# A decoder step's 299 panels: the 544 tokens cut 288 + 256 in place of 272 + 272

## The chip, the core and the metric

The kernel runs on one core of one Trainium2 chip. The metric is the device time of one execution in microseconds (us). The time before is the median of three runs. One further execution was recorded by the hardware profiler; its page and its trace are what the argument rests on.

## What is computed

One inference step of a small decoder: 544 tokens (a prompt of 512 and 8 samples of 4) pass two layers, each with a feed-forward block, a mixer and a second feed-forward block, and a final norm. Everything is float32. Cut to the part that the change touches:

```python
def swiglu(x, w_gate, w_up, w_down):            # D = 1024, D_FF = 2816
    return (jax.nn.silu(x @ w_gate) * (x @ w_up)) @ w_down

for l in range(2):
    x = x + 0.5 * swiglu(rms_norm(x, ffn1_norm[l]), *ffn1[l])
    x = x + mixer(rms_norm(x, mix_norm[l]))     # l = 0: window attention and a gated MLP
    x = x + 0.5 * swiglu(rms_norm(x, ffn2_norm[l]), *ffn2[l])   # l = 1: short convolution and latent attention
y = rms_norm(x, final_norm)

# both mixers: one projection in, small per-head work, one projection out
p = h @ w_in
out = concatenate([a, b], -1) @ w_out
```

Prompt and sample tokens share every weight, so the program lays them side by side as 544 columns.

## The kernel before

**Data.** Features lie on the 128 partitions and tokens along the row: `x` is `[128, 8, 544]`, eight tiles of 128 features. A matmul therefore has 128 x 128 weights as its stationary operand and a run of token columns as its moving operand.

**Exact products from three.** A float32 product is made from three matmuls of the rounded type `fp32r`. Every weight panel is split by ScalarE into `w_hi` (the rounded value, `split_hi`, L1210) and by VectorE into `w_lo` (the rest, `split_lo`, L1533). The activations are split the same way into `hx_hi`/`hx_lo` (input of a block), `hid_hi`/`hid_lo` (hidden layer), `mix_hi`/`mix_lo` (mixer output) and `cq_hi`/`cq_lo` (latent queries). Of the four products hi x hi, hi x lo and lo x hi are summed.

**A panel** is one 128-column strip of a weight matrix: K tiles of 128 x 128, with K = 8, 11 (second matrix of a feed-forward block, hidden halves of 1408) or 6 (latent queries). The function `panel` (L632) runs over its K tiles. For each tile it issues three pairs of matmuls at L646: both token halves for hi x hi, both for hi x lo, both for lo x hi. A half is 272 columns (`TH`, L21). In sum there are 299 panels with 2568 tiles, so 15408 matmuls. Every one of them loads its 128 x 128 weights again (a LDWEIGHTS, in the profile "PEld").

**Accumulators.** PSUM has 8 banks of 512 float32 columns. Panel n uses slot n % 2, which is banks 0 and 1 or banks 2 and 3; the first half is summed in columns 0 to 271 of the first of them, the second half in columns 0 to 271 of the second (`acc_of`, L419). The readers see an accumulator as two runs of 272 and view their SBUF operands the same way with `halves` (L415).

**Order and overlap.** SyncE loads raw panels two ahead. ScalarE and VectorE split panel n + 2 once panel n has released its buffers (`panel_done`); TensorE starts panel n when `w_lo_done` says that its weights are split and `acc_read` that panel n - 2 has been read out. VectorE reads the accumulators: `gate` (L1611) and `up` (L1614) times the norm, and the sum into `x` (L1561, `add_to_x`). Statistics of the norms are plain float32 matmuls (`stats`, L665) of two times 272 columns in banks 4 and 5.

**The output projections** are begun before their input is whole: `even_out_begin` and `even_out_end` (L876, L883), and `out_begin` and `mixer_out` in the odd layer, run some tiles for the first half of the tokens alone (`token_halves=(0,)`), and for the second half alone later.

```python
for w, r, one in ((hi, rhs_hi, 0), (hi, rhs_lo, 1), (lo, rhs_hi, 2)):
    for a in token_halves:
        last = pe.matmul(acc[slot][0:m, a, 0:TH], w, r[:, t, a * TH:(a + 1) * TH], ...)
```

Of the kernel before, what the change touches and what calls it, by code (L numbers as in the profile page):

```python
# [20 lines left out]
TH = T // 2  # L21
DT = D // P
# [74 lines left out]
def decoder_step(nc, d):  # L97
    ctx = ExitStack()
    with ctx:
# [21 lines left out]
        hid_hi = place("hid_hi", [P, FT, T], F32R)  # L121
        hid_lo = place("hid_lo", [P, FT, T], F32R)
# [31 lines left out]
        mix_hi = put("mix_hi", [P, DT, T], F32R)  # L154
        mix_lo = put("mix_lo", [P, DT, T], F32R)
# [43 lines left out]
        prob_t = [at(f"prob_t{s}", PROB_T, F32, mix_lo.manual_sbuf_range[0] + GROUP * size([P, T]) + s * size(PROB_T))  # L199
# [17 lines left out]
        cq_hi = put("cq_hi", [P, QT, T], F32R)  # L217
        cq_lo = put("cq_lo", [P, QT, T], F32R)
# [48 lines left out]
        for s, t in enumerate((mix_hi, mix_lo)):  # L267
            vals[s] = at(f"vals{s}", VALS, F32, t.manual_sbuf_range[0] + (CT + 2) * size([P, T]))
# [20 lines left out]
        acc = [ps[:, 2 * s:2 * s + 2, :] for s in range(2)]  # L289
# [129 lines left out]
        def acc_of(slot, rows=P):  # L419
            return acc[slot][0:rows, :, 0:TH]  # L420

# [209 lines left out]
        def _(pe):  # L631
            def panel(n, slot, rhs_hi, rhs_lo, tiles, wait_input=None, m=P, begin=True, end=True, token_halves=(0, 1), stop=None, first=False):  # L632
# [39 lines left out]
            def ffn(start, f, norm):  # L672
                for c in range(CHUNKS):
                    n0 = start + c * (2 * FT + DT)
                    done = (f * CHUNKS + c) * FT
                    i0 = 0
                    if c == 0:
                        def split_input(t):
                            if f == 0 and t == 0:
                                pe.wait_ge(first_lo, 1)  # L680
                            if f == 0 and t == DT // 2:
                                pe.wait_ge(w_lo_done, 1)
                            pe.wait_ge(hx_done, DT * norm + t + 1)
                        panel(n0, n0 % 2, hx_hi, hx_lo, range(DT), split_input, first=(f == 0))
                        if f:
                            stats(sumsq_steps(norm))
                        panel(n0 + 1, (n0 + 1) % 2, hx_hi, hx_lo, range(DT))
                        if f == 0:
                            panel(2, 0, hx_hi, hx_lo, range(DT // 2), end=False)
                            pe.wait_ge(consts_landed, CONSTS)  # L690
                            stats(0)
                            panel(2, 0, hx_hi, hx_lo, range(DT // 2, DT), begin=False)
                            panel(3, 1, hx_hi, hx_lo, range(DT))
                        i0 = 1 if f else 2
                    with pe.Fori(i0, FT) as i:
                        for s in range(2):
                            panel(n0 + 2 * i + s, (n0 + s) % 2, hx_hi, hx_lo, range(DT))
# [6 lines left out]
                    panel(n1, n1 % 2, hid_hi, hid_lo, range(FT), hidden)  # L704
                    panel(n1 + 1, (n1 + 1) % 2, hid_hi, hid_lo, range(FT))
                    with pe.Fori(1, DT // 2) as i:
                        for s in range(2):
                            panel(n1 + 2 * i + s, (n1 + s) % 2, hid_hi, hid_lo, range(FT))

            def mixer_out_begin(start, tiles, pieces, which=(0, 1)):  # L710

                pe.wait_ge(mix_done, pieces)
                for t in which:
                    panel(start + t, (start + t) % 2, mix_hi, mix_lo, tiles, end=False)

            def mixer_out(start, early, late, pieces, token_halves=(0, 1)):

                pe.wait_ge(mix_done, pieces)
                for t in range(2):
                    panel(start + t, (start + t) % 2, mix_hi, mix_lo, late, begin=False, token_halves=token_halves)  # L720
                for t in range(2, DT):
                    panel(start + t, (start + t) % 2, mix_hi, mix_lo, early + late)
# [153 lines left out]
            def even_out_begin(t):  # L876

                n = EVEN_OUT + t
                pe.wait_ge(mix_done, even_piece("gate", 2) + 1)
                panel(n, n % 2, mix_hi, mix_lo, SGU_TILES[:3], end=False)  # L880
                panel(n, n % 2, mix_hi, mix_lo, SWA_TILES, begin=False, end=False, token_halves=(0,))

            def even_out_end(t):  # L883
# [3 lines left out]
                for a in range(2):  # L887
                    panel(n, n % 2, mix_hi, mix_lo, SGU_TILES[3:], begin=False, end=False, token_halves=(a,), stop=(a == 0))
                panel(n, n % 2, mix_hi, mix_lo, SWA_TILES, begin=False, token_halves=(1,))

            def even():
                def split_input(t):
                    pe.wait_ge(hx_done, DT + t + 1)
                for t in range(EVEN_IN):
                    n = S_EVEN + t
                    k = t - FIRST_UNIT
                    if k < 0:
                        panel(n, n % 2, hx_hi, hx_lo, range(DT), split_input if t == 0 else None)
                    else:
                        panel(n, n % 2, hx_hi, hx_lo, range(DT // 2), end=False)  # L900
# [3 lines left out]
                        panel(n, n % 2, hx_hi, hx_lo, range(DT // 2, DT), begin=False)  # L904
# [36 lines left out]
                for t in range(2, DT):  # L941
                    panel(EVEN_OUT + t, (EVEN_OUT + t) % 2, mix_hi, mix_lo, SGU_TILES + SWA_TILES)
# [162 lines left out]
            def out_begin(t):  # L1105
# [3 lines left out]
                panel(n, n % 2, mix_hi, mix_lo, CONV_TILES, end=False)  # L1109
                panel(n, n % 2, mix_hi, mix_lo, MLA_TILES, begin=False, end=False, token_halves=(0,), stop=True)  # L1110
# [38 lines left out]
            def odd():  # L1149
                def split_input(t):  # L1150
                    pe.wait_ge(hx_done, 4 * DT + t + 1)
                for t in range(ODD_IN):
                    n = S_ODD + t
                    panel(n, n % 2, hx_hi, hx_lo, range(DT), split_input if t == 0 else None)
# [5 lines left out]
                for h in range(HEADS):  # L1160
# [4 lines left out]
                    panel(n, n % 2, cq_hi, cq_lo, range(QT), split_cq if h == 0 else None)  # L1165
# [38 lines left out]
        def _(act):  # L1204
# [25 lines left out]
            def first_tiles():  # L1230
# [7 lines left out]
                act.activation(halves(gate[:]), acc_of(0), ACT.Copy).then_inc(acc_read, 1)  # L1238
# [4 lines left out]
                act.activation(halves(up[:]), acc_of(1), ACT.Copy).then_inc(acc_read, 1)  # L1243
# [277 lines left out]
        def _(dve):  # L1521
# [46 lines left out]
            def first_tiles():  # L1568
# [23 lines left out]
                dve.tensor_tensor(halves(gate[:]), acc_of(0), halves(rinv[:]), ALU.mult).then_inc(acc_read, 1)  # L1592
# [3 lines left out]
                dve.tensor_tensor(halves(up[:]), acc_of(1), halves(rinv[:]), ALU.mult).then_inc(acc_read, 1)  # L1596
# [7 lines left out]
            def ffn(start, f, norm):  # L1604
                for c in range(CHUNKS):
# [3 lines left out]
                    def tile(i, cols):  # L1609
                        dve.wait_ge(panel_done, n0 + 2 * i + 1)  # L1610
                        dve.tensor_tensor(halves(gate[:]), acc_of(n0 % 2), halves(rinv[:]), ALU.mult).then_inc(acc_read, 1)  # L1611
                        split_lo(n0 + 2 * i + 2, n0 % 2, cols)
                        dve.wait_ge(panel_done, n0 + 2 * i + 2)
                        dve.tensor_tensor(halves(up[:]), acc_of((n0 + 1) % 2), halves(rinv[:]), ALU.mult).then_inc(acc_read, 1)  # L1614
# [318 lines left out]
            def odd():  # L1933
# [40 lines left out]
                for h in range(HEADS):  # L1974
# [9 lines left out]
                    dve.tensor_tensor(halves(qf[0:QK, h, :]), acc_of(n % 2, QK), halves(gate[0:QK, :]), ALU.mult)  # L1984
                    dve.tensor_tensor(halves(silu[NOPE:QK, :]), ps[QK:P, 2 * (n % 2):2 * (n % 2) + 2, 0:TH], halves(sin[QK:P, :]), ALU.mult)\
# [355 lines left out]
```

## Time and profile before

| | |
|---|---|
| median of three runs | 2168.84 us (2167.95 to 2171.72) |
| profiled execution: span, from its first to its last instruction | 2169.2 us |
| profiled execution: own time | the span; the page gives no other |
| TensorE busy with matmuls | 2121.6 us (98%), 16662 of them |
| LDWEIGHTS | 2040.0 us (94%), 16662 |
| VectorE busy | 1028.8 us (47%) |
| ScalarE busy | 690.9 us (32%) |
| GpSimd busy | 274.7 us (13%) |
| mean DMA rate | 101 GB/s |

A busy time of TensorE sums pipelined matmuls whose ends are modelled, so the duration of one (289 ns) is no measure of what it costs in a stream; the distance from one start to the next is. That distance comes from a stretch without waits, divided by its matmuls. The mean granted clock of TensorE was 0.990 of full speed.

### The profile page before, as it was taken

To read this page: it belongs to the slowest core of one execution; us is meant where nothing else is said; L and a number is where in the kernel's file an instruction comes from. 1 tells how busy PE (TensorE), PEld (TensorE's weight loads), DVE (VectorE), ACT (ScalarE), POOL (GpSimd) and SP (SyncE) were. 2 spreads that over 40 slices of the span, in tenths; PEclk is the share of its full clock that TensorE was granted. 3 is DMA by queue.
4 is the path that set the end of the run, shared out by engine and by line. 5 is a ranking of instruction groups with operands and counts; after the bars stand their busy time and mean duration, and the time that the engine had idled before them with its cause. 6 is when DMAs were issued, how large, how long until landed. Compare 5 with 4: busy or idle time off the path is not lost.

```text
span 2169.2 us, 41417 instructions
## 1 busy us (share of the span) xinstructions
PE 2121.6 (98%) x16662; PEld 2040.0 (94%) x16662; DVE 1028.8 (47%) x1300; ACT 690.9 (32%) x908; POOL 274.7 (13%) x290
## 2 busy tenths in 40 slices
PE   9999999999999999999999999999988899999997
PEld 8999999997999999999999999999844799999997
DVE  6442444567654324455442444656835364424443
ACT  5221222237254212224441222222334244412221
POOL 0000111300310000021000001403145320000012
PEclk9999999999999999999999999999999999999999
DMA  3222432222132222222222222322589322222221
GB/s 143 87 96 79 131 108 94 91 69 73 69 107 89 91 83 88 89 93 71 86 102 83 78 90 96 112 91 83 153 236 267 117 85 87 102 82 78 87 100 68
DMA packets 68710, 218.65 MB, mean 101 GB/s; under 512 B 10186, under 2 KB 22645, under 8 KB 68544
## 3 DMA queue, kind: packets, MB, share of 16 engines
q1 hardware_dynamic: 58864, 191.00, 26.2%
q0 software_dynamic: 9184, 24.80, 4.1%
q10 hardware_dynamic: 576, 1.67, 0.2%
q8 instruction: 58, 0.95, 0.2%
q14 instruction: 28, 0.23, 0.0%
HBM read 212.67 MB, written 5.78 MB: 101 GB/s over the span
## 4 chain that ended last, share of the span: by engine, by line
PE 92%; DVE 3%; ACT 1%; DMA 1%; issue 1%; SPq 1%; DVEq 0%; ACTq 0%
PE ps L646 87%; PE ps L1067 1%; DVE rinv L1543 1%; DMA keys<-pool_kt 1%; DVE w_lo L1533 1%; PE ps L1094 1%; SPq L523 0%; PE ps L999 0%; ACT prob L1311 0%; DMA x<-xT 0%; PE ps L974 0%; PE ps L665 0%; PE ps L949 0%; PE ps L986 0%; PE ps L960 0%
## 5 line engine op out<-in xcount | busy, mean ns | idle before, releaser
L1210 ACT ACTIVATE w_hi<-raw 128x1024 fp32r<-128x1024 f32 (+2 forms) x298 | 334.8, 1124 | 1181.4 <-PE ps L646 1173.4
L646 PE MATMUL ps<-hx_hi,w_hi 128*128 128x272 f32 x3376 | 702.6, 289 | 5.1 <-DVE w_lo L1533 2.9
L646 PE MATMUL ps<-hx_hi,w_lo 128*128 128x272 f32 x3376 | 699.5, 289 | 0.0
L646 PE MATMUL ps<-hx_lo,w_hi 128*128 128x272 f32 x3376 | 696.9, 288 | 0.0
L646 PEld LDWEIGHTS ps<-hx_hi,w_hi 128*128 128x128 f32 x3376 | 531.8, 188 | 9.9 <-issue 5.8
L646 PEld LDWEIGHTS ps<-hx_lo,w_hi 128*128 128x128 f32 x3376 | 531.5, 189 | 0.0
L646 PEld LDWEIGHTS ps<-hx_hi,w_lo 128*128 128x128 f32 x3376 | 527.8, 189 | 0.0
L1533 DVE TENSOR_TENSOR w_lo<-raw,w_hi 128x1024 fp32r<-128x1024 f32 (+2 forms) x298 | 421.1, 1413 | 97.0 <-ACT w_hi L1210 96.7
L646 PE MATMUL ps<-hid_hi,w_hi 128*128 128x272 f32 x1408 | 291.1, 288 | 0.0
L646 PE MATMUL ps<-hid_lo,w_hi 128*128 128x272 f32 x1408 | 290.9, 288 | 0.0
L646 PE MATMUL ps<-hid_hi,w_lo 128*128 128x272 f32 x1408 | 290.8, 288 | 0.0
L646 PEld LDWEIGHTS ps<-hid_hi,w_hi 128*128 128x128 f32 x1408 | 220.0, 188 | 0.5 <-issue 0.5
L646 PEld LDWEIGHTS ps<-hid_lo,w_hi 128*128 128x128 f32 x1408 | 220.2, 188 | 0.0
L646 PEld LDWEIGHTS ps<-hid_hi,w_lo 128*128 128x128 f32 x1408 | 220.1, 188 | 0.0
L1561 DVE SCALAR_TENSOR_TENSOR x<-ps,x 128x544 f32 (+1 forms) x80 | 57.9, 724 | 319.0 <-PE ps L646 319.0
L1614 DVE TENSOR_TENSOR up<-ps,rinv 128x544 f32<-128x544 f32 x86 | 62.3, 725 | 287.8 <-PE ps L646 287.8
L1611 DVE TENSOR_TENSOR gate<-ps,rinv 128x544 f32<-128x544 f32 x86 | 62.3, 725 | 229.2 <-PE ps L646 228.5
L2072 POOL TENSOR_TENSOR sumsq<-x 128x544 f32<-128x544 f32 x6 | 6.6, 1092 | 1094.7 <-DVE x L1561 1094.7
L2077 POOL TENSOR_TENSOR sumsq<-sumsq,square 128x544 f32<-128x544 f32 x47 | 110.2, 2344 | 3.7
L548 POOL DMA_DIRECT2D vals<-pool_v x128 | 69.4, 542 | 86.5 <-issue 40.8
L1554 DVE SCALAR_TENSOR_TENSOR hx_lo<-x,gains,hx_hi 128x544 fp32r<-128x544 f32 (+1 forms) x48 | 74.8, 1568 | 2.5 <-ACT hx_hi L1227 2.5
L1268 ACT ACTIVATE hid_hi<-prod 128x544 f32 (+1 forms) x86 | 56.8, 660 | 47.0 <-DVE prod L1617 45.8
(315 smaller groups left out, 1516.5 us busy)
## 6 DMA issues: line engine op xcount, KB each, us to landing
raw<-gu SPq DMA_DIRECT2D x175, 512.0 KB, 3.2
raw<-down SPq DMA_DIRECT2D x64, 704.0 KB, 4.0
keys<-pool_kt SPq DMA_DIRECT2D x128, 144.0 KB, 4.5
vals<-pool_v POOLq DMA_DIRECT2D x128, 128.0 KB, 4.7
raw<-odd_in SPq DMA_DIRECT2D x21, 512.0 KB, 3.2
raw<-even_in SPq DMA_DIRECT2D x14, 512.0 KB, 3.2
raw<-even_out SPq DMA_DIRECT2D x8, 512.0 KB, 3.2
raw<-odd_out SPq DMA_DIRECT2D x8, 512.0 KB, 3.9
```

Source lines behind the costliest of these rows:

```text
L548: eng.dma_start(vals[home][:, b], d["pool_v"][bass.ds(page, 1)].rearrange("a p c -> (a p) c"))\
L646: last = pe.matmul(acc[slot][0:m, a, 0:TH], w, r[:, t, a * TH:(a + 1) * TH], start=(begin and t == tiles[0] and one == 0), stop=((end if s ...
L1067: last = pe.matmul(ps[q:q + NS, 5, :], qa[0:QK, j, g * GB + b, :], keys[u % K_SLOTS][:, :, j, :], start=(j == 0), stop=(j == 2))
L1094: pe.matmul(ps[q:q + NS, 7, 0:KV_LORA], p_st[:, k, q:q + NS], vals[VAL_HOME[u]][:, b, :], start=(k == 0), stop=(k == 3)).then_inc(valued[b ...
L1210: act.activation(w_hi[slot][:, 0:cols], raw[slot][:, 0:cols], ACT.Copy).then_inc(w_hi_done, 1)
L1268: act.activation(tile_of(hid_hi, i), prod[:], ACT.Copy).then_inc(hid_hi_done, 1)
L1533: dve.tensor_tensor(w_lo[slot][:, 0:cols], raw[slot][:, 0:cols], w_hi[slot][:, 0:cols].bitcast(F32), ALU.subtract).then_inc(w_lo_done, 1)
L1554: dve.scalar_tensor_tensor(out=tile_of(hx_lo, m), in0=tile_of(x, m), scalar=gains[:, norm, bass.ds(m, 1)], in1=tile_of(hx_hi, m).bitcast(F ...
L1561: dve.scalar_tensor_tensor(out=xm, in0=acc_of(slot), scalar=factor, in1=xm, op0=ALU.mult, op1=ALU.add)\
L1611: dve.tensor_tensor(halves(gate[:]), acc_of(n0 % 2), halves(rinv[:]), ALU.mult).then_inc(acc_read, 1)
L1614: dve.tensor_tensor(halves(up[:]), acc_of((n0 + 1) % 2), halves(rinv[:]), ALU.mult).then_inc(acc_read, 1)
L2077: pool.tensor_tensor(sumsq[:], sumsq[:], square[:], ALU.add).then_inc(sumsq_step, 1)
```

## The change

Each panel's 544 tokens are cut after column 288 in place of 272, so that the first matmul of a pair has 288 columns and the second 256. The two parts of an accumulator are put against the border between its two banks: the first in columns 224 to 511 of the first bank, the second in columns 0 to 255 of the second. So an accumulator is one run of 544 columns, and its readers take it, and their SBUF operands, as one run. Hi and lo parts of an activation become one tensor `[128, 2, K, 544]` with the same addresses as the two before. Counts and order of instructions stay as they are on every engine. The `stats` matmuls keep 272 + 272.

```diff
+SPLIT = 288
...
-        hx_hi = place("hx_hi", [P, DT, T], F32R)
-        hx_lo = place("hx_lo", [P, DT, T], F32R)
+        hx = place("hx", [P, 2, DT, T], F32R)
+        hx_hi, hx_lo = hx[:, 0], hx[:, 1]
...
-        acc = [ps[:, 2 * s:2 * s + 2, :] for s in range(2)]
+        BANK = 512
...
-        def acc_of(slot, rows=P):
-            return acc[slot][0:rows, :, 0:TH]
+        def acc_of(slot, rows=P, split=SPLIT):
+
+            at0 = 2 * slot * BANK + BANK - split
+            return ps_flat[rows if isinstance(rows, slice) else slice(0, rows), at0:at0 + T]
...
-                    for w, r, one in ((hi, rhs_hi, 0), (hi, rhs_lo, 1), (lo, rhs_hi, 2)):
-                        for a in token_halves:
-                            last = pe.matmul(acc[slot][0:m, a, 0:TH], w, r[:, t, a * TH:(a + 1) * TH],
-                                             start=(begin and t == tiles[0] and one == 0),
-                                             stop=((end if stop is None else stop) and t == tiles[-1] and one == 2))
+                    opens = begin and t == tiles[0]
+                    closes = (end if stop is None else stop) and t == tiles[-1]
+                    for a in token_halves:
+                        c0, c1 = (0, split) if a == 0 else (split, T)
+                        out = acc_of(slot, m, split)[:, c0:c1]
+                        pe.matmul(out, hi, rhs[:, 0, t, c0:c1], start=opens, stop=False)
+                    for a in token_halves:
+                        c0, c1 = (0, split) if a == 0 else (split, T)
+                        pe.matmul(acc_of(slot, m, split)[:, c0:c1], hi, rhs[:, 1, t, c0:c1], start=False, stop=False)
+                    for a in token_halves:
+                        c0, c1 = (0, split) if a == 0 else (split, T)
+                        last = pe.matmul(acc_of(slot, m, split)[:, c0:c1], lo, rhs[:, 0, t, c0:c1], start=False, stop=closes)
...
             def scaled(n, out, by, rows=P):
...
-                dve.tensor_tensor(halves(out), acc_of(n % 2, rows), halves(by), ALU.mult).then_inc(acc_read, 1)
+                dve.tensor_tensor(out, acc_of(n % 2, rows), by, ALU.mult).then_inc(acc_read, 1)
...
-            def add_to_x(n, slot, m, factor):
+            def add_to_x(n, slot, m, factor, split=SPLIT):
...
-                xm = halves(tile_of(x, m))
-                dve.scalar_tensor_tensor(out=xm, in0=acc_of(slot), scalar=factor, in1=xm, op0=ALU.mult, op1=ALU.add)\
+                xm = tile_of(x, m)
+                dve.scalar_tensor_tensor(out=xm, in0=acc_of(slot, split=split), scalar=factor, in1=xm, op0=ALU.mult, op1=ALU.add)\
```

`mix`, `hid` and `cq` are joined as `hx` is, and the other readers of an accumulator lose their `halves` in the same way.

## Rows read from the trace of the kernel before

**Rows 1.** The profile's page: span, and busy time, share and instructions of each engine.

```profile
span 2169.2 us, 41417 instructions
PE 2121.6 (98%) x16662; PEld 2040.0 (94%) x16662; DVE 1028.8 (47%) x1300; ACT 690.9 (32%) x908; POOL 274.7 (13%) x290
```

**Rows 2.** The page's chain that ended last: shares of the span by engine.

```profile
PE 92%; DVE 3%; ACT 1%; DMA 1%; issue 1%; SPq 1%; DVEq 0%; ACTq 0%
```

**Rows 3.** Groups by form, TensorE, L646: count, busy us, mean ns, idle before.

```profile
L646 PE MATMUL ps<-hx_hi,w_hi 128*128 128x272 f32 x3376 | 702.6, 289 | 5.1 <-DVE w_lo L1533 2.9 <-DVE hx_lo L1554 2.2
L646 PE MATMUL ps<-hid_hi,w_hi 128*128 128x272 f32 x1408 | 291.1, 288 | 0.0
L646 PE MATMUL ps<-mix_hi,w_hi 128*128 128x272 f32 x256 | 57.4, 294 | 3.8 <-DVE mix_lo L1566 2.1 <-DVE w_lo L1533 1.7
L646 PE MATMUL ps<-cq_hi,w_hi 128*128 128x272 f32 x96 | 20.3, 292 | 0.4 <-DVE w_lo L1533 0.4
```

**Rows 4.** The chain in order of time: start us, us, line and count of instructions.

```profile
144.63 270.59 PE ps L646 x2160
...
609.26 391.79 PE ps L646 x3120
...
1768.16 385.73 PE ps L646 x3072
```

**Rows 5.** Windows, TensorE: us, busy and count, granted clock, DMA share, GB/s.

```profile
250.00:300.00 50.00, 50.00 (x401) 1.00 0.47 137
429.00:432.00 3.00, 3.00 (x15) 0.50 0.02 5
```

**Rows 6.** Timeline, 428.5 to 430 us: start us, us, engine, line, operation, count.

```profile
428.68 0.65 PE L646 MATMUL ps<-hx_lo,w_hi 128*128 128x272 f32 x2
...
429.13 0.66 PE L646 MATMUL ps<-hx_hi,w_lo 128*128 128x272 f32 x2
...
429.58 0.66 PE L646 MATMUL ps<-hx_hi,w_hi 128*128 128x272 f32 x2
```

**Rows 7.** Timeline, plain float32 matmuls of 272 and of 512 columns.

```profile
415.06 1.08 PE L665 MATMUL ps<-sumsq,ones 128*128 128x272 f32 x4
...
1570.94 2.31 PE L960 MATMUL ps<-w_uv,ckv 128*128 128x512 f32 x5
```

**Rows 8.** Lines L665 and L960: count, duration ns minimum/median/maximum, first and last start.

```profile
L665 PE MATMUL ps<-sumsq,ones x36: 391/392/393, 25.5 to 2154.4; 128*128 128x272 f32 x36
...
L960 PE MATMUL ps<-w_uv,ckv x16: 592/592/697, 1570.1 to 1583.0; 128*128 128x512 f32 x16
```

**Rows 9.** Timeline, 522.6 to 523.9 us, weight loads alone.

```profile
522.68 0.97 PEld L754 LDWEIGHTS ps<-sgu_w,v_ln 128*128 128x128 f32 x8
```

**Rows 10.** Lines L646 and L754: count, duration ns minimum/median/maximum.

```profile
L646 PEld LDWEIGHTS ps<-hid_hi,w_hi x1408: 186/188/189, 144.6 to 2153.0; 128*128 128x128 f32 x176
...
L754 PEld LDWEIGHTS ps<-sgu_w,v_ln x32: 186/192/338, 522.7 to 543.1; 128*128 128x128 f32 x32
```

**Rows 11.** Groups by form, VectorE: reading PSUM as two runs, and SBUF as one.

```profile
L1617 DVE TENSOR_TENSOR prod<-up,silu 128x544 f32<-128x544 f32 x86 | 62.4, 725 | 9.0
L1614 DVE TENSOR_TENSOR up<-ps,rinv 128x544 f32<-128x544 f32 x86 | 62.3, 725 | 287.8 <-PE ps L646 287.8
```

**Rows 12.** Chain in order of time around the odd layer's output projection.

```profile
1695.38 4.72 PE ps L646 x36
1700.54 4.53 PE ps L646 x36
...
1712.13 3.10 PE ps L646 x12
1715.31 1.07 ACT w_hi L1210
1716.40 1.84 DVE w_lo L1533
```

More of the change, by code:

```diff
@@ L153, in decoder_step @@
         put = region(region_hid, end_hid)
-        mix_hi = put("mix_hi", [P, DT, T], F32R)
-        mix_lo = put("mix_lo", [P, DT, T], F32R)
+        mix = put("mix", [P, 2, DT, T], F32R)
+        mix_hi, mix_lo = mix[:, 0], mix[:, 1]
+        mix_base = [region_hid + s * size([P, DT, T]) for s in range(2)]
         spare = region_hid + 2 * size([P, DT, T])
@@ L631, in _, with panel @@
         def _(pe):
-            def panel(n, slot, rhs_hi, rhs_lo, tiles, wait_input=None, m=P, begin=True, end=True, token_halves=(0, 1), stop=None, first=False):
+            def panel(n, slot, rhs, tiles, wait_input=None, m=P, begin=True, end=True, token_halves=(0, 1), stop=None, first=False, split=SPLIT):
                 if begin:
@@ L696, in ffn @@
                         for s in range(2):
-                            panel(n0 + 2 * i + s, (n0 + s) % 2, hx_hi, hx_lo, range(DT))
+                            panel(n0 + 2 * i + s, (n0 + s) % 2, hx, range(DT))
                     if f == 0 and c == 0:
@@ L713, in mixer_out_begin @@
                 for t in which:
-                    panel(start + t, (start + t) % 2, mix_hi, mix_lo, tiles, end=False)
+                    panel(start + t, (start + t) % 2, mix, tiles, end=False)
             def mixer_out(start, early, late, pieces, token_halves=(0, 1)):
@@ L879, in even_out_begin @@
                 pe.wait_ge(mix_done, even_piece("gate", 2) + 1)
-                panel(n, n % 2, mix_hi, mix_lo, SGU_TILES[:3], end=False)
-                panel(n, n % 2, mix_hi, mix_lo, SWA_TILES, begin=False, end=False, token_halves=(0,))
+                panel(n, n % 2, mix, SGU_TILES[:3], end=False)
+                panel(n, n % 2, mix, SWA_TILES, begin=False, end=False, token_halves=(0,))
             def even_out_end(t):
@@ L897, in even @@
                     if k < 0:
-                        panel(n, n % 2, hx_hi, hx_lo, range(DT), split_input if t == 0 else None)
+                        panel(n, n % 2, hx, range(DT), split_input if t == 0 else None)
                     else:
-                        panel(n, n % 2, hx_hi, hx_lo, range(DT // 2), end=False)
+                        panel(n, n % 2, hx, range(DT // 2), end=False)
                         unit_score(k)
@@ L903, in even @@
                             unit_values(k - 2)
-                        panel(n, n % 2, hx_hi, hx_lo, range(DT // 2, DT), begin=False)
+                        panel(n, n % 2, hx, range(DT // 2, DT), begin=False)
                         if k >= 1:
@@ L941, in even @@
                 for t in range(2, DT):
-                    panel(EVEN_OUT + t, (EVEN_OUT + t) % 2, mix_hi, mix_lo, SGU_TILES + SWA_TILES)
+                    panel(EVEN_OUT + t, (EVEN_OUT + t) % 2, mix, SGU_TILES + SWA_TILES)
             def nope_keys(p):
@@ L1108, in out_begin @@
                 pe.wait_ge(mix_done, MLA_PIECE + HEADS)
-                panel(n, n % 2, mix_hi, mix_lo, CONV_TILES, end=False)
-                panel(n, n % 2, mix_hi, mix_lo, MLA_TILES, begin=False, end=False, token_halves=(0,), stop=True)
+                panel(n, n % 2, mix, CONV_TILES, end=False)
+                panel(n, n % 2, mix, MLA_TILES, begin=False, end=False, token_halves=(0,), stop=True)
             def attend():
@@ L1153, in odd @@
                     n = S_ODD + t
-                    panel(n, n % 2, hx_hi, hx_lo, range(DT), split_input if t == 0 else None)
+                    panel(n, n % 2, hx, range(DT), split_input if t == 0 else None)
                     if t == 0:
@@ L1164, in split_cq @@
                         pe.wait_ge(cq_done, t + 1)
-                    panel(n, n % 2, cq_hi, cq_lo, range(QT), split_cq if h == 0 else None)
+                    panel(n, n % 2, cq, range(QT), split_cq if h == 0 else None)
                     if h == 0:
@@ L1237, in first_tiles @@
                 act.wait_ge(panel_done, 1)
-                act.activation(halves(gate[:]), acc_of(0), ACT.Copy).then_inc(acc_read, 1)
+                act.activation(gate[:], acc_of(0), ACT.Copy).then_inc(acc_read, 1)
                 split_hi(2, 0, DT * P)
@@ L1591, in first_tiles @@
                 dve.wait_ge(panel_done, 3)
[L1592 removed]
+                dve.tensor_tensor(gate[:], acc_of(0), rinv[:], ALU.mult).then_inc(acc_read, 1)
                 dve.wait_ge(hid_hi_done, 1)
```

50 lines of the change are left out of this document (25 added, 25 removed).

## The prediction

> **What bounds the kernel.** I read the page first: TensorE is busy for 98% of the span, VectorE for 47%, ScalarE for 32% [rows 1]. Busy matmuls overlap, so that alone proves little; the chain that ended last says it better, 92% of it is TensorE [rows 2]. In order of time this chain is a few long stretches in which nothing but L646 runs [rows 4]. The line is the matmul of `panel`. Its groups hold 3376, 1408, 256 and 96 matmuls, each times three (hi x hi, hi x lo, lo x hi; one of the three is shown): 15408 matmuls, or **7704 pairs** [rows 3]. The idle time ahead of them is under 10 us in all. So the change is worth what it does to the time of one pair, times 7704. Everything else is cover.
>
> **What a matmul costs in the stream.** The duration of 289 ns in the groups overlaps the next one and is no price. The chain gives it: 270.59 us for 2160 matmuls is 125.3 ns each; 391.79 for 3120 and 385.73 for 3072 are both 125.6 [rows 4]. The first stretch has inputs of eight tiles (`hx`) alone, the other two also `hid`. The granted clock there is the full one, 2.4 GHz [rows 5]. 272 columns at one per cycle are 113.3 ns, so each matmul has an **excess e(272) = 12.0 ns**, and a pair takes 250.6 ns. 7704 pairs are 1931 us, 89% of the span.
>
> Three comparisons show what this excess is not.
> - At the lower level, 1.2 GHz [rows 5], two pairs of the same matmuls take 0.90 us, 225 ns a matmul [rows 6]; 272 columns at 1.2 GHz are 226.7. The excess is gone, to the 0.01 us that the rows resolve. The array does not round 272 up to a next multiple of 32: 288 columns would have taken 240.
> - Plain float32 matmuls of 272 columns, at the full clock, start (1.08 - 0.39) / 3 = 0.23 us apart, and those of 512 columns (2.31 - 0.59) / 4 = 0.43 [rows 7, 8]. That is two cycles a column (226.7 and 426.7) and some 2 to 3 ns, the same at both widths. With columns coming at half the rate there is again hardly an excess, and none that sees the width or an uneven end.
> - Eight weight loads follow each other in 0.97 us, the last one taking 0.19, so one each 0.11 us [rows 9, 10]. The load inside the panels shows 188 ns as those do 192 [rows 10]. So a load needs some 111 ns, not 125, and it isn't slower beside fp32r columns. It doesn't set the pace.
>
> What is left: at the full rate the columns don't come quite as fast as the array could take them, by 12 ns in 113.
>
> **The change, part by part.**
>
> *Widths.* A pair goes from 2 x (113.3 + 12.0) to 120.0 + e(288) + 106.7 + e(256). The columns are 544 either way, 226.7 ns. The pair changes by e(288) + e(256) - 24.0. No row has an fp32r matmul of another width, so I bound it. If e is a fixed charge per matmul, or grows in proportion to the columns, or any mix, the change is **0**. Lowest: both excesses fall to the 2.3 of the plain ones, -19.4 ns a pair, -149 us. Highest: the short matmul stays at 125.3 and the long one keeps its 12.0, +6.7 ns a pair, +51 us. I take 0, since both nearest rows (plain, 272 and 512) have an excess that is the same at two widths. Term: 0 us, with the ends kept for the rivals.
>
> *Place of the streams.* The second half's first column was 1088 bytes behind the first's and is now 1152 behind; in PSUM the first half begins at column 224 and no longer at 0. What places can do, with equal widths, is seen between the stretches: 125.3 against 125.6 ns, where a third or so of the matmuls differ in their tensor [rows 4], so up to 3 x 0.3 = 0.9 ns for such a one, 1.8 a pair, 14 us of either sign. I take 0, as nothing says which sign.
>
> *Readers.* VectorE takes 725 ns to read an accumulator as two runs, and 725 for an operation on SBUF as one run [rows 11]; one run across the border should be 725 too. If it were 60 ns dearer or cheaper, nothing would move: VectorE waits 287.8 us in front of L1614 alone for TensorE, 3.3 us each time [rows 11]. If that cover were gone, 172 reads of `gate` and `up` would cost 10 us.
>
> *Ends.* A panel now ends in a matmul of 256 columns, so its readers start 6.7 ns earlier. That helps only where TensorE then waits for them, some 25 places: -0.2 us. In the odd layer's output projection, 24 first halves alone (within the 36s) [rows 12] get 6.7 ns longer, +0.16 us, and 12 second halves get shorter, in a piece that by its 3.10 us runs mostly at the lower clock, -0.16. Together nothing.
>
> **Sum.** 2169.2 - 0.2 = 2169.0 us for the profiled execution. It lies 0.4 us over the median of the runs, so I predict **2169**.
>
> **Rivals.**
>
> *R1, pieces of 128 bytes.* 272 columns are 8.5 pieces of 32 columns. Each half touches 9, a pair 18; after the change 9 + 8 = 17. If the excess of 24.0 ns a pair goes with pieces touched, it falls by 1/18, 1.3 ns, or 10 us: 2159. For it: the excess appears only at the full rate of columns, as if it came from fetching them. Against: plain matmuls of 8.5 pieces show nothing. The Trainium skill, SBUF - State Buffer, Specifications, speaks of lines of 16 bytes with a penalty for each new one; both cuts fall on such lines and a pair crosses 136 of them either way, so by that page the sum stays 2169.
>
> *R2, whole steps.* If at the full rate a matmul is paid by whole steps of 32 columns, 272 already costs as 288: the long one stays at 125.3 and the short one takes 112.0. -13.3 ns a pair, -103 us: 2066. Against it stand the low clock and the plain matmuls, which show no step. For it: the 12.0 lies above the 6.7 that rounding would add, so it has room.
>
> *R3, the short matmul doesn't cover its weight load.* This is the slower side. Each matmul loads weights while its predecessor runs. With fixed excess, a 256-column matmul takes 106.7 + 12.0 = 118.7 ns. If load and hand-over take longer than that in this stream, the short one waits while the long one gives nothing back. It decides from 118.7 on; at today's 125.3 it is the upper end, +51 us: 2220; halfway, 122, it is +25: 2195. Against it: 111 ns for a load in a row of eight. For it: those ran beside columns at half the rate. The Trainium skill, TensorE: Matmul & The Clock Gate, LDWEIGHTS, gives columns over 1.2, which for 128 columns is 106.7 ns, just the bare time of 256 columns. By that figure the load stays covered and the sum stays 2169; the row's 0.11 us agrees with it within its resolution.
>
> *R4, place.* The new starts are worse ones: +14 us, 2183. For and against: only the 0.3 ns between stretches.
>
> *R5, it doesn't do what it says.* Counts, addresses of tensors and order are as before, and the matmuls read 288 and 256 in the program. I give it nothing of its own.
>
> **Chances.** No change 0.44, with a range of its own from 2165 to 2173. R1 and a lucky placement 0.21. R2 0.11. R3 0.14, a third of it over 2195. R4 0.10. A measurement of this kernel tells about 0.2% (4.3 us, 0.56 ns a pair) from no change. So faster 0.32, same 0.44, slower 0.24. The range leaves out R2 and the upper part of R3, 0.17 or so: 2148 to 2193.
>
> **What would show it.** The first stretch of the chain again has 2160 matmuls of L646 in 270.6 us. In the timeline starts alternate 132.0 and 118.7 ns. R1 shows 269.2 us for the stretch, R2 256.2, R3 up to 277.8 with equal distances near 125 behind the short matmuls, or 132 and 125; R4 272.5. LDWEIGHTS stay at 188 ns, and reads of accumulators at 725. I am wrong if that stretch is off by more than 0.6 us, and wrong in the cover if waits of TensorE at L646 for VectorE grow by more than a few us.

## The result: 0.46% faster, by the `hx` panels and not by the `hid` panels

The changed kernel takes 2156.77 us in the median of six runs (2155.48 to 2158.99); the kernel before, run beside it, 2167.43 (2163.34 to 2171.72). The ratio is 0.9954, interval 0.9942 to 0.9965, so about 10 us less.

The page of the changed kernel, in the order of [rows 1, 2]: span, busy times, the chain by engine. L646 is now L652, L655 and L658, one line for each of the three products.

```profile
span 2155.1 us, 41426 instructions
...
PE 2105.9 (98%) x16662; PEld 2024.7 (94%) x16662; DVE 1028.8 (48%) x1300; ACT 691.0 (32%) x908; POOL 274.4 (13%) x290
...
PE 92%; DVE 4%; ACT 1%; DMA 1%; issue 1%; SPq 1%; DVEq 0%; ACTq 0%
PE ps L655 29%; PE ps L652 29%; PE ps L658 29%; PE ps L1077 1%; DVE rinv L1553 1%; DMA keys<-pool_kt 1%; DVE w_lo L1543 1%; PE ps L1104 1%; SPq L527 0%; PE ps L1009 0%; ACT prob L1321 0%; DMA x<-xT 0%; PE ps L984 0%; PE ps L675 0%; PE ps L959 0%
```

The kernel is bound as before, and only the length of its stream shrank. VectorE's groups answer [rows 11]: reading an accumulator as one run is worth a nanosecond at most.

```profile
L1627 DVE TENSOR_TENSOR prod<-up,silu 128x544 f32<-128x544 f32 x86 | 62.4, 725 | 9.0
...
L1624 DVE TENSOR_TENSOR up<-ps,rinv 128x544 f32<-128x544 f32 x86 | 62.3, 724 | 282.3 <-PE ps L658 282.3
```

Where the time went shows in windows of a feed-forward block (columns: window, length, busy and count of matmuls, clock, DMA share, GB/s). The first window of each kernel holds `hx` panels, the second `hid` panels. A window also counts the two or three matmuls in progress at its start, as they last 289 ns and start 125 apart. Before:

```profile
1010.00:1120.00 110.00, 110.00 (x881) 1.00 0.26 92
1130.00:1190.00 60.00, 60.00 (x482) 1.00 0.23 78
```

After:

```profile
1002.00:1112.00 110.00, 110.00 (x890) 1.00 0.27 92
1122.00:1182.00 60.00, 60.00 (x479) 1.00 0.24 80
```

More `hx` matmuls fit into the same time, and in this stretch fewer `hid` matmuls. Exact figures come from the trace's start stamps, in ns: the mean distance from one matmul's start to the next, over all of a kind, without the few above 160 ns, where something waits.

| ns from start to start | first of a pair | second | pair |
|---|---|---|---|
| before, hx | 125.3 | 125.3 | 250.6 |
| before, hid | 125.5 | 125.5 | 250.9 |
| after, hx | 130.6 (288 columns) | 117.4 (256) | 248.0 |
| after, hid | 134.3 (288) | 117.2 (256) | 251.5 |

`mix` and `cq` panels went with `hx` (130.9 + 117.4 and 130.7 + 117.3). The excess over columns at 2.4 GHz, 12.0 ns at 272 columns, became 10.6 for 288 columns and 10.7 for 256 in `hx`, and 14.3 and 10.5 in `hid`. In sum 5592 pairs times -2.6 and 2112 times +0.6 are -14.5 + 1.3 = -13 us. The profiled spans differ by 14.1, the medians by 10 to 11.

The 250.9 of `hid` before is a mean of two prices. In the long stretches from 144 and from 1008 us [rows 4 show the first] a `hid` pair took 250.1 ns in almost every panel, in those from 609 and from 1768 us 251.7. The instructions are the same, `hid` stands at the same addresses, and each of the two weight buffers serves every second panel. (Each kernel has one profiled execution.) The windows above lie in the stretch from 1008 us. In the one from 1768 us, before and then after, there is no such difference:

```profile
1890.00:1950.00 60.00, 60.00 (x479) 1.00 0.23 78
```

```profile
1878.00:1938.00 60.00, 60.00 (x479) 1.00 0.24 79
```

After the change all `hid` panels are at 251.5. So `hid` lost 1.4 ns a pair in two stretches and gained 0.2 in the other two. No experiment varied what picks between the two prices, and that stays open.

So there were two questions: what made `hx` pairs cheaper, and why `hid` pairs didn't follow.

### The profile page after: what moved, and what is told of

Its sections match the earlier page's. It is cut to its first block, busy times and chain, and to the rows that moved or that the text cites. A ratio compares the mean times of both kernels' runs of the same rounds, so it can differ in the third digit from the quotient of the medians.

```text
span 2155.1 us, 41426 instructions
## 1 busy us (share of the span) xinstructions
PE 2105.9 (98%) x16662; PEld 2024.7 (94%) x16662; DVE 1028.8 (48%) x1300; ACT 691.0 (32%) x908; POOL 274.4 (13%) x290
## 4 chain that ended last, share of the span: by engine, by line
PE 92%; DVE 4%; ACT 1%; DMA 1%; issue 1%; SPq 1%; DVEq 0%; ACTq 0%
PE ps L655 29%; PE ps L652 29%; PE ps L658 29%; PE ps L1077 1%; DVE rinv L1553 1%; DMA keys<-pool_kt 1%; DVE w_lo L1543 1%; PE ps L1104 1%; SPq L527 0%; PE ps L1009 0%; ACT prob L1321 0%; DMA x<-xT 0%; PE ps L984 0%; PE ps L675 0%; PE ps L959 0%
## 5 line engine op out<-in xcount | busy, mean ns | idle before, releaser
L652 PE MATMUL ps<-hx,w_hi 128*128 128x288 f32 (+1 forms) x3376 | 692.7, 286 | 5.8 <-DVE w_lo L1543 3.1
L655 PE MATMUL ps<-hx,w_hi 128*128 128x288 f32 (+1 forms) x3376 | 695.4, 287 | 0.0
L658 PE MATMUL ps<-hx,w_lo 128*128 128x288 f32 (+1 forms) x3376 | 692.6, 286 | 0.0
L652 PEld LDWEIGHTS ps<-hx,w_hi 128*128 128x128 f32 x3376 | 516.4, 188 | 10.9 <-issue 6.5
L658 PEld LDWEIGHTS ps<-hx,w_lo 128*128 128x128 f32 x3376 | 516.2, 188 | 0.0
L655 PEld LDWEIGHTS ps<-hx,w_hi 128*128 128x128 f32 x3376 | 514.6, 188 | 0.0
L655 PE MATMUL ps<-hid,w_hi 128*128 128x288 f32 (+1 forms) x1408 | 292.2, 289 | 0.0
L658 PE MATMUL ps<-hid,w_lo 128*128 128x288 f32 (+1 forms) x1408 | 291.7, 288 | 0.0
L652 PE MATMUL ps<-hid,w_hi 128*128 128x288 f32 (+1 forms) x1408 | 291.5, 288 | 0.0
L652 PEld LDWEIGHTS ps<-hid,w_hi 128*128 128x128 f32 x1408 | 215.2, 188 | 0.5 <-issue 0.5
L658 PEld LDWEIGHTS ps<-hid,w_lo 128*128 128x128 f32 x1408 | 215.3, 188 | 0.0
L655 PEld LDWEIGHTS ps<-hid,w_hi 128*128 128x128 f32 x1408 | 214.9, 188 | 0.0
L1564 DVE SCALAR_TENSOR_TENSOR hx<-x,gains,hx 128x544 fp32r<-128x544 f32 (+1 forms) x48 | 74.9, 1571 | 2.6 <-ACT hx L1237 2.6
L1278 ACT ACTIVATE hid<-prod 128x544 f32 (+1 forms) x86 | 56.9, 662 | 47.1 <-DVE prod L1627 46.1
```

Source lines behind the costliest of these rows:

```text
L652: pe.matmul(out, hi, rhs[:, 0, t, c0:c1], start=opens, stop=False)
L655: pe.matmul(acc_of(slot, m, split)[:, c0:c1], hi, rhs[:, 1, t, c0:c1], start=False, stop=False)
L658: last = pe.matmul(acc_of(slot, m, split)[:, c0:c1], lo, rhs[:, 0, t, c0:c1], start=False, stop=closes)
L1278: act.activation(tile_of(hid_hi, i), prod[:], ACT.Copy).then_inc(hid_hi_done, 1)
L1564: dve.scalar_tensor_tensor(out=tile_of(hx_lo, m), in0=tile_of(x, m), scalar=gains[:, norm, bass.ds(m, 1)], in1=tile_of(hx_hi, m).bitcast(F ...
```

## The experiments

For each kernel run in full I give the pair distances by the same count, and the ratio to the kernel before.

| kernel | hx pair | hid pair | median us | ratio (interval) |
|---|---|---|---|---|
| the change | 248.0 | 251.5 | 2156.77 | 0.9954 (0.9942 to 0.9965) |
| cut272_border | 250.6 | 250.5 | 2167.52 | 0.9997 (0.9988 to 1.0006) |
| cut256 | 249.5 | 251.4 | 2164.26 | 0.9985 (0.9974 to 0.9996) |
| cut280 | 254.1 | 250.7 | 2186.95 | 1.0091 (1.0068 to 1.0114) |
| hid_gap128 | 247.9 | 248.9 | 2155.07 | 0.9947 (0.9932 to 0.9962) |
| hid_gap256 | 247.9 | 247.7 | 2150.26 | 0.9917 (0.9900 to 0.9935) |
| hx_gap256 | 251.7 | 251.5 | 2174.75 | 1.0032 (1.0019 to 1.0045) |
| gap256_cut272 | 250.6 | 250.5 | 2167.09 | 1.0000 (0.9988 to 1.0011) |
| base128 | 247.9 | 251.5 | 2162.27 | 0.9978 (0.9967 to 0.9990) |

### The place in PSUM and the single run: cut272_border

```diff
-SPLIT = 288
+SPLIT = 272
```

> The changed kernel with the cut put back to 272 + 272; the accumulators stay against the bank border (columns 240 to 511 and 0 to 271) and are read as one run. Theory A (pieces of 128 bytes: 9 + 9 touched in place of 9 + 8): the whole gain is lost, ratio to the kernel before 1.000 within 0.1%, pairs at 250.6 ns. Theory B (the place in PSUM or the single run makes the gain): ratio 0.995, pairs at 249.3 ns.

2167.52 us, ratio 0.9997. The accumulators lie against the border and are read in one run, and nothing is gained. That half of the change is worth nothing, and theory B falls. It doesn't prove A: any theory about the cut expects this. The two prices of `hid` are here too, but the stretch from 1768 us now has the lower one, with every start in SBUF as before (482 matmuls in 60 us, where the kernel before had 479):

```profile
1890.00:1950.00 60.00, 60.00 (x482) 1.00 0.24 80
```

### Another cut with 17 pieces: cut256

```diff
-SPLIT = 288
+SPLIT = 256
```

> The changed kernel with the cut at 256, so 256 + 288; the second part starts 1024 bytes behind the first. Theory A (pieces touched: 8 + 9 = 17): as the change, ratio 0.995. Theory C (a gain that belongs to the widths 288 and 256 whatever their order): the same. Theory D (it belongs to where the long matmul starts): the first stretch of hx panels is no longer at 248 ns a pair, and the ratio differs from 0.995 by over 0.2%.

2164.26 us, ratio 0.9985. This is the same two widths in the other order, and the same 17 pieces of 128 bytes. Less than half of the gain is left, and `hx` pairs take 249.5 ns in place of 248.0. A and C both fall: neither the number of pieces nor the widths say what a pair costs. D stands.

### A cut at neither: cut280

```diff
-SPLIT = 288
+SPLIT = 280
```

> The changed kernel cut at 280, 280 + 264; the second part starts 1120 bytes behind. Theory A (pieces of 128 bytes touched, 9 + 9): ratio 1.000. A plain average of the two cuts: 0.998. By the streams (126.8 ns a matmul in place of 125.2 for the same sequence of addresses; Theory G, each cut has a price of its own that its starts set): slower, +1.6 ns in each of 15408 matmuls, +25 us, ratio 1.010 to 1.012.

2186.95 us, ratio 1.0091: slower by 19 us, though 280 lies between 272 and 288. `hx` pairs take 254.1 ns, `hid` pairs 250.7. A window of `hx` panels, to be held against 881 matmuls before and 890 after:

```profile
1019.00:1129.00 110.00, 110.00 (x867) 1.00 0.26 86
```

So the cost isn't anywhere near smooth in the cut. Theory G named the direction and nearly the size (1.010 to 1.012); it had taken the price of `hx` for all panels, and `hid` again went its own way.

### Streams alone: streams1, streams2, streams3

These kernels hold nothing but matmuls on data at the decoder's distances: fp32r, 128 x 128 weights loaded for each. Each kind has a line of its own, so that the profile keeps them apart. Each of the three was run once.

```diff
+            for off, cols, pc, wo, first, end in steps("sbefore"):
+                last = pe.matmul(psf[:, pc:pc + cols], wts[:, wo:wo + 128], big[:, off:off + cols], start=first, stop=end)
```

> Only streams of 96 fp32r matmuls, each kind on a line of its own; all of the decoder is left out and o_y is x, the other outputs are not written. Widths 256 to 512 from one start; 272, 288 and 256 from other starts; weights and PSUM at other places; then the kernel's own sequence of addresses before, after, with one part of the change alone, cut at 256 and at 280, and with lo 128 bytes further. Theory A: at one start, distances go by the pieces of 32 columns touched, so 264, 272, 280 and 288 cost the same excess over 288 columns, and 272 from 64 bytes in costs as 272 from 0. Theory of a fixed or proportional excess: distance grows evenly, 0.42 to 0.46 ns a column, and starts don't matter. The kernel's sequence before: 125.3 ns a matmul; after: 124.0; with lo 128 bytes further, after: 125.8 if theory E holds, 124.0 if it doesn't.

From one start and with one set of weights, 256 and 264 columns both take 120.0 ns, 272 take 125.4, 280 127.8, 288 131.6 and 512 226.7. A's equal prices from 264 to 288 aren't there, nor the even growth of the other theory. The excess of 272 columns goes from 10.0 to 13.4 ns with the start: 12.0 at 0 and at 256 bytes, 13.4 at 64, 13.3 at 320, 10.0 at 192 and at 448. The kernel's own sequence took 125.2 ns a matmul before (its real `hx`: 125.3) and 126.0 after with lo 128 bytes on (its real `hid`: 125.8). After with lo in place it took 124.5, which is 0.5 over the real `hx`, in a stream of 96; the longer one below takes 124.1. With PSUM as in the change and the cut at 272, 125.2; with the cut at 288 and PSUM left at column 0, 124.0, the whole gain. So the stream alone makes the times, without VectorE, ScalarE or a DMA beside it.

> Only streams of 240 fp32r matmuls, each kind on a line of its own, the decoder left out and the outputs but o_y not written. Widths 128 to 496 swept over eight starts 64 bytes apart; then the kernel's sequence of addresses before and after; with the second start alone moved to 1152 bytes (272 + 272 columns, one gap), with the widths alone changed (288 + 256, second start 1088); lo shifted by 64 to 384 bytes against hi, before and after; other pitches of the tiles; weights shifted. A fixed charge (Theory F): the excess over columns at 2.4 GHz is the same at all widths from 256 on, 11 to 13 ns, and below 256 the distance stops falling at the weight load's time, about 110 ns. Theory S (the second start makes the gain): start alone 124.0, widths alone 125.3. Theory W (the widths make it): the other way round. Theory E: after, lo + 128 costs 1.5 to 2 ns a matmul and lo + 256 nothing.

The two kinds of one stream each follow, then the two halves of the change, in the profile's answers for their lines (count, duration ns minimum/median/maximum, first and last start us, forms):

```profile
L213 PE MATMUL ps<-big,wts x240: 283/288/291, 399.0 to 428.9; 128*128 128x272 f32 x120
...
L215 PE MATMUL ps<-big,wts x240: 276/286/300, 429.0 to 458.7; 128*128 128x288 f32 x120
...
L217 PE MATMUL ps<-big,wts x240: 284/288/291, 458.8 to 488.9; 128*128 128x272 f32 x120
...
L219 PE MATMUL ps<-big,wts x240: 275/288/300, 489.1 to 519.1; 128*128 128x288 f32 x120
```

L213 is the sequence before, L215 the one after, L217 has the second start moved to 1152 bytes and 272 + 272 columns, L219 has 288 + 256 columns and the second start left at 1088. From first to last start there are 239 distances, which the 0.1 us of these rows give to 0.8 ns; the stamps in ns say:

| | widths 272 + 272 | widths 288 + 256 |
|---|---|---|
| second start at 1088 | 125.3 | 125.6 |
| second start at 1152 | 126.1 | **124.1** |

S and W both fall. Each part alone makes the stream slower, by 0.8 and 0.3 ns; only both together make it faster, by 1.2. There is no term for the width that can be added to a term for the place.

The same run prices the distance of lo from hi. After the change: in place 124.1, 64 bytes on 124.5, 128 bytes 125.9, 192 bytes 124.6, 256 bytes 124.1, 384 bytes 125.9. Theory E holds, with a period of 256 bytes. Before the change the same steps give 125.3, 125.5, 125.0, 126.1, 125.3 and 125.8: there 128 bytes on is slightly the best. And the weights count: 64 bytes on, the sequence after takes 125.5. But 128 bytes on it takes 123.9, and 256 bytes on 124.0, so a shift of the weights by 128 bytes costs this sequence nothing. The cheapest sequences of the run had another pitch: with tiles 2304 or 2560 bytes apart in place of 2176 the cut at 288 took 123.4 ns a matmul and the cut at 272 126.5 or more. No kernel was built with such a pitch.

Widths swept over eight starts, as rows of the same kind (from first to last start 239 distances each):

```profile
L193 PE MATMUL ps<-big,wts x240: 220/276/278, 47.7 to 74.3; 128*128 128x128 f32 x120
...
L195 PE MATMUL ps<-big,wts x240: 272/276/301, 74.4 to 101.2; 128*128 128x192 f32 x120
...
L199 PE MATMUL ps<-big,wts x240: 278/281/288, 128.5 to 156.8; 128*128 128x256 f32 x120
```

128 and 192 columns both take 111.7 ns: that is the weight load's floor. At 256 columns the mean is 118.3 and no start goes under 116.6. So the load is covered, with 5 ns to spare. The excess itself is 11.7 ns at 256 and at 272 columns, 15.0 at 288, 13.3 at 320, 15.3 at 384, 15.0 at 448 and 18.3 at 496. Theory F's "same at all widths", 11 to 13 ns, holds at 256 and 272 columns and at no other width from there on.

> Streams of 192 fp32r matmuls alone, the decoder left out, the outputs but o_y not written; hx addresses of the changed kernel. Cuts from 260 to 286 columns; five other orders of a tile's six matmuls, for 288 + 256 and for 272 + 272; the base moved by 32 to 384 bytes; two addresses in turn, 64 to 448 bytes apart. Theory P (a fixed charge of 24 to 32 array cycles that depends on where one stream starts against the next, repeating every 256 or 512 bytes): a cut between 260 and 286 gives 124 to 127 ns without order in the width, other orders of the same six matmuls change the mean by up to 1.5 ns, the two-address streams repeat after 256 bytes. Theory V (cuts at whole 64 bytes are good, others bad, nothing else counts): orders change nothing, cuts at 272 and 288 are the only ones under 125.5.

Cuts, in ns a matmul: 260 126.6, 264 125.5, 268 125.5, 270 126.7, 274 126.4, 276 126.1, 280 127.1, 284 125.0, 286 126.1, and 288 124.0, which no other cut reaches. Other orders of the six matmuls change the sequence after from 124.0 to as much as 125.6 (the second product with its halves in reverse order); the sequence before goes from 125.3 to 126.1 at most. V falls, by the orders and by the cut at 284. P's signs are there. Its size is too narrow, though: 32 cycles are 13.3 ns, and the mean excess of 288 columns was 14.3 in `hid` and 15.0 in streams2. With the whole sequence moved against the weights by 32, 64 and 192 bytes it takes 125.3 to 125.5 ns, by 128 and 384 bytes 124.0. The cleanest rows are two addresses in turn, 256 columns each, the second 0, 64, 128, 192 and 256 bytes (on top of 4096) behind the first:

```profile
L250 PE MATMUL ps<-big,wts x192: 277/283/283, 697.9 to 720.8; 128*128 128x256 f32 x192
L252 PE MATMUL ps<-big,wts x192: 276/280/289, 720.9 to 743.4; 128*128 128x256 f32 x192
L254 PE MATMUL ps<-big,wts x192: 276/281/289, 743.6 to 766.3; 128*128 128x256 f32 x192
L256 PE MATMUL ps<-big,wts x192: 277/279/282, 766.4 to 788.7; 128*128 128x256 f32 x192
L258 PE MATMUL ps<-big,wts x192: 278/283/283, 788.8 to 811.7; 128*128 128x256 f32 x192
```

The means are 120.0, 118.1, 118.8, 116.7 and again 120.0, and from there the same four once more. The excess moves between 10.0 and 13.3 ns, 24 and 32 cycles at 2.4 GHz, and repeats after 256 bytes.

### The hid panels: hid_gap128 and hid_gap256

`hx_lo` lies 17408 bytes behind `hx_hi`, a multiple of 256. `hid_lo` lies 23936 bytes behind `hid_hi`, which is 128 bytes off such a multiple. A gap of 128 bytes puts it right.

```diff
+PAD = 32
...
-        hid = place("hid", [P, 2, FT, T], F32R)
-        hid_hi, hid_lo = hid[:, 0], hid[:, 1]
+        hid = place("hid", [P, 2 * FT * T + PAD], F32R)
+        hid_hi, hid_lo = hid = [hid[:, s * (FT * T + PAD):s * (FT * T + PAD) + FT * T].rearrange("p (k t) -> p k t", t=T) for s in range(2)]
```

> The changed kernel with a gap of 128 bytes between hid_hi and hid_lo, so that both start at the same place within 512 bytes, as hx_hi and hx_lo do. After the change a pair takes 248.0 ns in hx panels and 251.5 in hid panels. Theory E (the distance of lo from hi makes the 3.5 ns): hid pairs fall to 248.0 ns, 2112 pairs give 7.4 us, ratio 0.992. Theory A (pieces touched): nothing, ratio 0.995. The rest of what is allocated behind moves by 128 bytes: if that costs, hx panels change too.

`hid` pairs fell from 251.5 to 248.9 ns, most of the way to E's 248.0, and `hx` pairs stayed. The total hardly moved: 2155.07 us, and the profiled span is 2155.1 as after the change. By its windows the odd layer's attention had grown, from the first `cq` panel to the output projection. After the change, then with the gap:

```profile
1511.80:1684.00 172.20, 154.92 (x1074) 0.96 0.79 222
```

```profile
1507.60:1685.50 177.90, 156.18 (x1074) 0.94 0.79 214
```

The next kernel adds 128 bytes more behind `hid_lo`, so that the buffers behind move by 256 in all. (In it, and in the two gap kernels after it, two small buffers of the attention, `s_l` and `s_rs`, are joined into one as well.)

```diff
+        top[0] += 4 * PAD
```

> The changed kernel with 128 bytes between hid_hi and hid_lo and 128 more behind hid_lo, so that all that follows moves by 256 bytes in place of 128. With the gap of 128 alone the hid pairs fell from 251.5 to 248.9 ns (5.5 us in 2112 pairs) but the attention of the odd layer took 5.7 us more. Theory E' (the gain of the gap is real, and the loss came from where the buffers behind landed): attention back at 172 us, ratio to before 0.9925 to 0.9935. Rival (the attention waits for its page transfers and gives back whatever is gained ahead of it, or it scatters by itself): attention again above 175 us, ratio 0.9945.

2150.26 us, ratio 0.9917, the fastest of these kernels, though its interval just overlaps that of hid_gap128. Its `hid` window, to be held against 479 and 482 matmuls in the same 60 us:

```profile
1120.00:1180.00 60.00, 60.00 (x487) 1.00 0.27 87
```

Here `hid` pairs are down to 247.7 ns, another 1.2 under hid_gap128. Where this 1.2 comes from isn't shown. With the gap of 128 alone the weights stood 128 bytes off, but they did so for `hx` too, whose pairs stayed at 247.9, and in streams2 that shift costs nothing. And in hid_gap128 the first panel of every run of eight `hid` panels took 247.7 to 247.8 ns a pair, and only the seven behind it 249.1, with the same starts: again two prices for one sequence. The attention took 174.3 us, between the two:

```profile
1506.90:1681.20 174.30, 156.49 (x1075) 0.95 0.80 221
```

So E' and its rival both miss: the ratio is under what either gave, and the attention lies between them.

### The same gap where it hurts: hx_gap256

```diff
-        hx = place("hx", [P, 2, DT, T], F32R)
-        hx_hi, hx_lo = hx[:, 0], hx[:, 1]
+        hx = place("hx", [P, 2 * DT * T + PAD], F32R)
+        hx_hi, hx_lo = hx = [hx[:, s * (DT * T + PAD):s * (DT * T + PAD) + DT * T].rearrange("p (k t) -> p k t", t=T) for s in range(2)]
+        top[0] += 4 * PAD
```

> The changed kernel with the 128 bytes put between hx_hi and hx_lo instead (and 128 behind), so that hx is as hid is: lo not congruent to hi within 256 bytes. Theory E: hx pairs rise from 248.0 to about 251.5 ns, 5064 pairs give +18 us, ratio 1.003 to 1.005. If the place of lo doesn't matter: 0.9954.

`hx` pairs went from 248.0 to 251.7 ns, `hid` stayed at 251.5, and the kernel is slower than before the change: 2174.75 us, ratio 1.0032. Its window of `hx` panels holds 877 matmuls, where the changed kernel's holds 890:

```profile
1014.00:1124.00 110.00, 110.00 (x877) 1.00 0.26 89
```

So 128 bytes between two tensors turn this change's gain into a loss. With hid_gap256 this is the same cause, put on and taken off.

### The gap without the cut: gap256_cut272

> hid_gap256 (ratio 0.9917) with the cut put back to 272. If cut and gap each had a gain of their own, the gap would give its 5 us here too, ratio 0.9975. Theory P (only the sum of all starts against each other counts; the streams gave 125.3 ns for 272 with lo congruent and 125.0 with lo 128 bytes on): no gain at all, ratio 0.999 to 1.002, hid pairs at 250.5.

It is hid_gap256 with `SPLIT = 272`. 2167.09 us, ratio 1.0000, both kinds of pair at 250.5 or 250.6 ns. The gap is worth 8 us of `hid` pairs (2112 times 3.8 ns) with the cut at 288 and at most 0.4 ns a pair with it at 272. That is P's forecast, and neither gain stands alone. But P's "only the sum of all starts" is too strong: the two prices of `hid` in the kernel before came from the same starts.

### Everything moved by 128 bytes: base128

```diff
-        base = (nc.sbuf_base + 255) // 256 * 256
+        base = (nc.sbuf_base + 255) // 256 * 256 + 128
```

> The changed kernel with everything in SBUF moved up by 128 bytes, weights too, so that no start changes against another. Panels: 124.0 and 125.8 ns as after the change. Theory K (key and value buffers 128 bytes off slow the attention, as hid_gap128's 177.9 us against 172.2 suggest): attention 176 to 179 us, ratio 0.9975. Rival (that 5.7 us was where the transfers happened to fall in time): attention 170 to 174 us, ratio 0.9954.

The panels didn't change, as no start moved against another. The ratio came out at 0.9978, as theory K has it, but not where K puts it: in the profile the attention took 171.7 us (1514.9 to 1686.6), less than after the change. What had grown was the stretch of the even mixer, 136.9 us against 134.4, at a lower granted clock, 0.95 against 0.97. That stretch accounts for 2.5 us. The profiled execution, at 2159.31 us, was 3 us under the median of its runs, and what the others lost isn't in any trace; their mean granted clock was 0.988 or 0.989 in those over 2164 us and 0.990 to 0.992 in those under 2161. The stretch of the even mixer after the change, then in base128:

```profile
407.10:541.50 134.40, 128.25 (x1025) 0.97 0.23 77
```

```profile
407.60:544.50 136.90, 131.23 (x1024) 0.95 0.22 75
```

So K isn't shown. Outside the panels, profiled executions of nearly the same program differ by a few us, in the attention (168 to 178 us over all runs here) and in the even mixer (134 to 139). Whether the place of the buffers has a part in it stays open.

## Why the prediction was wrong

**The bound was right.** TensorE's stream at L646 sets the time, and the change came out as a difference per pair. Readers, their cover and the ends of panels moved nothing that shows: reads stayed at 725 ns, weight loads at 188, and TensorE's idle time ahead of `hx` panels went from 5.1 to 5.8 us. The weight load doesn't bind at 256 columns (R3): its floor is 111.7 ns, the short matmul takes 117 in the mean.

**The step that failed is "Widths", the term set at 0.** It took the excess to be a property of a matmul, e(272), with e(256) and e(288) to be found from the width alone, and chose 0 because plain matmuls show the same small excess at two widths. The runs show that there is no e(N). The excess of one and the same width goes from 10.0 to 13.4 ns with its start; `hx` and `hid`, with the same widths, got -2.6 and, in the mean, +0.6 ns a pair. Starts in `hx` alternate 130.6 and 117.4 ns, in `hid` 134.3 and 117.2, where the prediction had 132.0 and 118.7.

**"Place of the streams" was the right place to look and was set at 0 as well.** Its bound of 1.8 ns a pair rests on a misreading. The first long stretch was taken for `hx` alone, but a weight load of `hid_hi` stands at 144.6 us [rows 10], and 528 of its 1080 pairs are `hid`. It is the stretch with the most `hid`, and it is one of the cheap ones. The long stretch from 1008 us, with as many `hid` matmuls as the one of 391.79 us, took 125.3 ns each:

```profile
1008.52 390.98 PE ps L646 x3120
```

So the 0.3 ns was not what other tensors cost but the two prices of `hid`, spread over a third of the matmuls. The bound couldn't hold 2.6. And the two terms were added, while the table of streams2 shows that they don't add: width alone +0.3 ns a matmul, start alone +0.8, both -1.2.

**The sign that was named was a poor witness.** From first to last start the first stretch took 270.4 us before and 269.6 after, 0.7 less, just beyond the 0.6 that was allowed. In it 552 `hx` pairs fell by 2.7 ns and 528 `hid` pairs rose by 1.4, and the two nearly cancel.

**R1 came within 3 us for the wrong reason.** It gave -10 us by counting pieces of 128 bytes. cut256 has the same 17 pieces and a third of the gain; cut280 has 18, as before, and costs 19 us more. A number that fits is not a mechanism. R2's whole steps are refuted too: 288 columns rose from the 125.3 ns of 272 to 130.6, where R2 leaves them. R4 looked at the starts, but had them worse, +14 us; with both parts of the change together they came out better.

**The chances.** No change got 0.44 on the ground that nothing said which sign. But 0.56 ns a pair is already 0.2%, and the distances between its matmuls before lay between 119 and 132 ns, by the same start stamps. The sum's width should have come from that scatter, not from the likeness of two means.

**Two rules beside the measurements.** The Trainium skill, TensorE: Matmul & The Clock Gate, Back-to-back issue gap, gives columns over 2.4 plus 2.5 ns as the gap of an isolated matmul at the full clock, which for 256 columns makes an estimate of 109.2 ns, and says that in a stream of weight loads and matmuls both set the spacing. In these streams of fp32r with a weight load each, 128 and 192 columns cost the same 111.7 ns, which agrees with the second; at 256 columns no start gave less than 116.6, more than the formula or the load alone gives. The Trainium skill, SBUF - State Buffer, Specifications, counts lines of 16 bytes. Cuts at 272, 280 and 288 all fall on such lines and cross 136 of them a pair; the runs find 125.3, 127.1 and 124.0 ns a matmul. So the count of those lines doesn't price these cuts.

## What to carry to other kernels

Where a kernel is one long stream of fp32r matmuls, the starts of its operands are worth a trial of their own: here 128 bytes between the hi and the lo part were worth 0.4% one way and 0.8% the other, and no rule of width foretold it. Such trials are cheap, because a stream of the kernel's own addresses, without the kernel, gave the full kernel's distances to some tenths of a nanosecond, except that it shows one of two prices where the kernel has both. And don't add a term for width to a term for place before a run has shown them to add.

## What the hardware showed that I hadn't expected

- At the full clock a fp32r matmul with its weight load costs 24 to 32 array cycles over its columns where two starts alternate at 256 columns, and the choice within that repeats after 256 bytes of moving operand. At half the clock that excess isn't there, and for plain float32 it is 2 to 3 ns [rows 6, 7]. What in the chip takes these cycles is open: the runs vary addresses and widths and see distances, nothing more.
- The weights' address takes part: 64 bytes on, the same moving operands cost 125.5 ns in place of 124.1; 128 or 256 bytes on, that sequence lost nothing. A stream of one start and 272 columns took 126.7 ns in place of 125.4 whether the weights moved by 64, 128, 256 or 384 bytes, so no period of 256 bytes is shown for them.
- Distances settle into a fixed pattern. In one stream of 264 columns 93 of 95 distances are 120 ns, the same as for 256.
- One sequence of starts can have two prices: `hid` pairs at 250.1 or 251.7 ns before the change, for a whole stretch at a time, and at 247.8 or 249.1 in hid_gap128. So a price also depends on something besides the starts.
- The floor of a stream with a weight load for each matmul is 111.7 ns.
